# RWKV scan of a two-block model: four lanes of one unit each in place of two lanes of two units

### What is the reference?

```python
def rwkv7_scan(r, w, k, v, kk, a, S):
    """S_t = S_{t-1} (diag(w_t) - kk_t^T (a_t * kk_t)) + v_t^T k_t ;  y_t = S_t r_t."""
    ...
    def step(S, inp):
        rt, wt, kt, vt, kkt, at = inp
        sa = jnp.einsum("bhvk,bhk->bhv", S, -kkt)
        S = S * wt[:, :, None, :] + sa[..., None] * (kkt * at)[:, :, None, :] + vt[..., None] * kt[:, :, None, :]
        return S, jnp.einsum("bhvk,bhk->bhv", S, rt)

    S, ys = lax.scan(step, S, xs)
    return jnp.moveaxis(ys, 0, 2), S
```

### What does the change do?

The lanes become four, one for each unit, and each runs 23 // 4 = 5 slots behind the one before it. The steps, their order within a unit, the slots, the tiles and the waits stay.

```diff
@@ -3056,7 +3056,7 @@
 RW_SLOTS = ["KB", "LK", "C", "LKV", *(f"{kind}{l}" for l in RW_LEVELS for kind in "YDE"), "U", "O", "CT", "S"]
-RW_LATER = len(RW_SLOTS) // 2
+RW_LATER = len(RW_SLOTS) // len(RW_UNITS)
@@ -3076,8 +3076,8 @@
 def rwkv_order(engine):

-    lanes = [(rwkv_slot(engine, it, step) + g * RW_LATER, g, i, it, step) for g in (0, 1) for i, (it, step) in enumerate(rwkv_steps(engine))]
-    return [(it, step, [unit for unit in RW_UNITS if unit[1] == g]) for _, g, _, it, step in sorted(lanes)]
+    lanes = [(rwkv_slot(engine, it, step) + u * RW_LATER, u, i, it, step) for u in range(len(RW_UNITS)) for i, (it, step) in enumerate(rwkv_steps(engine))]
+    return [(it, step, [RW_UNITS[u]]) for _, u, _, it, step in sorted(lanes)]
```

### Where does the old version spend its time?

How to read it: one execution, slowest core, us unless ns; L and a number is a source line. 1 busy time by engine, 2 the same in 40 slices (tenths; PEclk the granted TensorE clock), 3 DMA queues, 4 the chain that set the end, 5 groups by cost and what they waited for, 6 DMA issues and landing times. The chain is left out here.

```text
span 3293.9 us, 65162 instructions
## 1 busy us (share of the span) xinstructions
PE 3056.1 (93%) x25960; PEld 2560.5 (78%) x25960; DVE 2355.5 (72%) x3483; ACT 1777.4 (54%) x2891; POOL 574.8 (17%) x620
## 2 busy tenths in 40 slices
PE   5998889999797999879999999998999999999998
PEld 3774568878673787679977898857888988988987
DVE  5769754467747344577947677554899999999998
ACT  2425343232314554344436444674888878878877
POOL 0007024321100333138223111430000000000000
PEclk8999989999898999989979998998999999999999
DMA  6536224446221000167732888302999999999997
GB/s 222 166 109 20 103 85 152 141 150 202 90 64 26 4 5 4 35 210 267 274 85 77 294 319 299 105 27 72 357 364 355 378 356 360 376 356 362 374 350 269
DMA packets 288982, 647.56 MB, mean 197 GB/s; under 512 B 24621, under 2 KB 145049, under 8 KB 288729
## 3 DMA queue, kind: packets, MB, share of 16 engines
q1 hardware_dynamic: 267849, 568.39, 50.3%
q0 software_dynamic: 20160, 73.41, 6.2%
q10 hardware_dynamic: 720, 2.23, 0.2%
HBM read 641.34 MB, written 1.05 MB: 195 GB/s over the span
## 5 line engine op out<-in xcount | busy, mean ns | idle before, releaser
L5025 DVE TENSOR_TENSOR weights_lo<-raw_ring,weights_hi 128x896 fp32r<-128x896 f32 (+1 forms) x376 | 413.4, 1126 | 48.9 <-ACT weights_hi L4954 39.7
L4954 ACT ACTIVATE weights_hi<-raw_ring 128x896 fp32r<-128x896 f32 (+1 forms) x376 | 366.8, 985 | 89.5 <-PE bank_pair L4901 88.6
L4901 PE MATMUL bank_pair<-weights_hi,expert_x_hi 128*128 128x448 f32 x1024 | 294.6, 369 | 5.1 <-DVE weights_lo L5025 5.1
L4901 PE MATMUL bank_pair<-weights_lo,expert_x_hi 128*128 128x448 f32 x1024 | 291.6, 366 | 0.0
L4901 PE MATMUL bank_pair<-weights_hi,expert_x_lo 128*128 128x448 f32 x1024 | 291.6, 366 | 0.0
L5025 DVE TENSOR_TENSOR weights_lo<-H,weights_hi 128x896 fp32r<-128x896 f32 (+1 forms) x240 | 263.8, 1133 | 21.9 <-ACT weights_hi L4954 14.3
L4954 ACT ACTIVATE weights_hi<-H 128x896 fp32r<-128x896 f32 (+1 forms) x240 | 236.7, 990 | 68.7 <-PE bank_pair L4901 68.7
L2704 DVE SCALAR_TENSOR_TENSOR conv<-bank_pair,vec,conv 128x189 f32<-128x189 f32 (+3 forms) x396 | 138.5, 429 | 147.9 <-ACT conv L2664 147.9
L4901 PEld LDWEIGHTS bank_pair<-weights_hi,expert_x_hi 128*128 128x128 f32 x1024 | 189.4, 188 | 22.0 <-issue 4.8
L4901 PEld LDWEIGHTS bank_pair<-weights_hi,expert_x_lo 128*128 128x128 f32 x1024 | 192.7, 188 | 15.7
L4901 PEld LDWEIGHTS bank_pair<-weights_lo,expert_x_hi 128*128 128x128 f32 x1024 | 192.6, 188 | 15.8
(11 more groups left out here) (803 smaller groups left out, 8120.7 us busy)
## 6 DMA issues: line engine op xcount, KB each, us to landing
raw_ring<-in_moe_w_gate SPq DMA_DIRECT2D x72, 896.0 KB, 6.7
raw_ring<-in_moe_w_up SPq DMA_DIRECT2D x64, 896.0 KB, 7.1
ring_up<-in_ffn_w_up SPq DMA_DIRECT2D x110, 512.0 KB, 4.2
raw_ring<-in_moe_w_down SPq DMA_DIRECT2D x48, 1024.0 KB, 7.3
mod_ring_ada<-in_w_ada POOLq DMA_DIRECT2D x84, 512.0 KB, 6.5
H<-in_moe_w_up SPq DMA_DIRECT2D x48, 896.0 KB, 7.2
ring_down<-in_ffn_w_down SPq DMA_DIRECT2D x66, 512.0 KB, 6.7
H<-in_moe_w_down SPq DMA_DIRECT2D x32, 1024.0 KB, 7.0
```

Source lines behind the costliest of these rows:

```text
L4901: ins = nc.tensor.matmul(banks[half][:, 0:b - a], x, w[:, a:b], start=start and i == 0, stop=stop and i == 2)
L4954: nc.scalar.activation(hi[:, u % CUTS, 0:n].bitcast(F32R), raw_part(u), ACT.Copy).then_inc(cut.sem, 1)
L5025: nc.vector.tensor_tensor(lo[:, u % CUTS, 0:n].bitcast(F32R), raw_part(u)[:, 0:n], hi[:, u % CUTS, 0:n], ALU.subtract).then_inc(parted.sem, 1)
```

### How fast was the old version?

| | before |
|---|---|
| median of 3 runs | 3302.44 us (3286.84 to 3305.99) |
| the profiled execution: its time, its span | 3295.68 us, 3293.9 us |
| TensorE matmul (PE) busy over the span | 3056.1 us (93%) |
| VectorE (DVE) busy | 2355.5 us (72%) |
| ScalarE (ACT) busy | 1777.4 us (54%) |
| GpSimd (POOL) busy | 574.8 us (17%) |
| mean granted TensorE clock, share of full speed | 0.956 |

### What did the forecast say?

TensorE was taken to bound the scan, the only part changed; -8 us for queues, +13.5 for array shape and +3 for ends gave about 8 us more, 3310 us, range 3284 to 3330.

### Faster or slower?

Run time stayed within half a per cent, up by 0.37%.

| | before | after |
|---|---|---|
| median | 3295.51 us (20 runs, 3284.62 to 3305.99) | 3306.63 us (20 runs, 3296.28 to 3316.84) |
| ratio after / before | | 1.0037, 95% interval 1.0026 to 1.0047 |
| scan, first to last matmul start, profiled execution | 306.6 us | 324.2 us |
| idle of TensorE ahead of the scan | 10.2 us | 8.9 us |
| span of the profiled execution | 3293.9 us | 3302.7 us |

The change costs about 11 us (3306.6 - 3295.5), under half a per cent. With 20 runs of the kernel before, its median is 3295.5 us and not the 3302.4 of the first three. The scan of the profiled execution is 17.6 us longer and starts 1.3 us sooner after the work ahead of it.

A forecast was written before the change was run, and what follows sets the result against it.

The forecast's parts named there:

- The ends: Start and end of the scan: last lane 15 slots late, one unit in the outer five slots; 3 us more.
- The visits to 128-wide weights: TensorE's array shape in the scan: 21 visits per chunk for 8, at 0.13 us each; 13.5 us more.
- The waits: TensorE's 19.8 us of idle mid-scan: one unit at a time shortens ScalarE and VectorE queues; 8 us less.
- The other side: Scan: single units each pay stalls a pair shares, the 19.8 us double; 3339 us, slower by over 1%, chance 0.09.

### Why was the prediction right, and where its sum was not?

The forecast was about 8 us more and no change beyond 1%; the kernel became 11 us slower (ratio 1.0037, 1.0026 to 1.0047). The direction and the size hold, but the sum got there by terms that were each mis-sized, and the 3310 us that it gave came near the measured 3306.6 partly by luck: it started from the median of three runs, 3302.4 us, which twenty runs put at 3295.5. **The main cause of the 11 us is the two ends of the scan, which lost about 11 us net and which the prediction put at 3 us; a longer stay at the lower clock, for which the sum had no term, is a part of that loss.**

**The ends.** The scan is four independent units of work whose steps are merged into one order, by lanes that run some places (slots) behind each other. With four lanes the last one begins 15 slots late instead of 11, and for the first and the last five slots a single unit runs. Both kernels cut into the start, the middle in which all four units run, and the end, from where the first unit issues its last step (us, then busy us of PE, PEld, DVE, ACT and POOL with their instructions, granted clock, DMA share, GB/s), before:

```profile
1066.50:1086.60 20.10, 17.76 (x368) 13.70 (x368) 4.95 (x14) 7.53 (x22) 7.49 (x14) 0.73 0.01 2
1086.60:1360.60 274.00, 251.87 (x9244) 222.02 (x9241) 116.63 (x370) 146.80 (x484) 85.33 (x138) 1.00 0.02 5
1360.60:1373.30 12.70, 11.03 (x452) 9.21 (x448) 4.46 (x13) 3.84 (x14) 0.00 (x0) 1.00 0.02 5
```

and after:

```profile
1061.70:1092.40 30.70, 24.52 (x481) 18.95 (x481) 6.67 (x20) 9.23 (x27) 9.28 (x17) 0.58 0.01 2
1092.40:1366.90 274.50, 265.63 (x9005) 222.22 (x9003) 124.92 (x361) 150.32 (x477) 85.20 (x137) 0.99 0.02 4
1366.90:1386.00 19.10, 14.95 (x566) 12.23 (x570) 6.44 (x18) 4.99 (x17) 0.00 (x0) 1.00 0.02 4
```

The start grew from 20.1 to 30.7 us and the end from 12.7 to 19.1, together 17 us; the middle stayed at 274 us. The scan has 720 steps of a unit. The longer ends hold 67 of them in place of 52, and 15 steps take 15 x 0.41 = 6.2 us in the middle (274 us for 668 steps), so the ends lose about 11 us net. A run that undid only them, with the lanes in pairs in the first and the last chunk and single in between, took 3296.8 us, 1.0013 of before (1.0001 to 1.0024): about 4 us of loss in place of 12 by the ratios. The interval of the change, 1.0026 to 1.0047, lies above that of this run, if barely. With the start alone undone it was 1.0029 (1.0016 to 1.0043).

Why was the term 3 us? It was read from the idle time of TensorE in the two ends of the old order (3.2 and 4.1 us), as if the new order could only stretch that a little. A single unit is bound by its own chain, not by TensorE's work. Three rows of the end after the change (start us, us, group, idle before and its releaser) show it:

```profile
1379.78 0.43 PE L3221 MATMUL bank_pair<-e,c 64*64 64x32 f32 x16 [0.99 <-DVE e L3413]
...
1383.93 0.34 PE L3204 MATMUL bank_pair<-rk,Y 64*64 64x64 f32 x8 [0.48 <-ACT c L3350]
...
1385.62 0.34 PE L3204 MATMUL bank_pair<-Y,turned 64*64 64x64 f32 x8 [1.00 <-DVE Y L3430]
```

Each of these steps waits 0.5 to 1.0 us for ScalarE or VectorE, and no other unit's step fills the wait. At the start the granted clock comes on top: it stayed longer at the lower of its two levels (0.50 of full speed, 1.2 GHz). The first stretch of the scan at that level, before:

```profile
1066.60:1077.50 10.90, 9.56 (x140) 7.62 (x142) 1.70 (x4) 2.52 (x6) 6.11 (x12) 0.50 0.01 2
```

and after:

```profile
1061.80:1087.50 25.70, 19.73 (x304) 14.99 (x308) 4.07 (x11) 7.16 (x20) 9.18 (x16) 0.50 0.01 2
```

With products put ahead of the scan the start ran at full clock and took 22.8 us with four lanes and 16.3 with two, so of the 10.6 us that the start had lost 4.1 belong to the clock and 6.5 to single units.

**The clock, which the sum left out.** The page before gives a mean of 0.956, and the first stretch of the scan stood at 0.76; the sum has no term for a change in it. In the profiled executions 10.9 us of the scan ran at the lower level before, and 29.2 after. Among the timed runs of one kernel, 0.001 more of mean granted clock goes with about 2.5 us less. The 20 runs of the change average 0.9550; the runs of the kernel before that were timed beside the experiments average 0.9574 to 0.9581. By that slope 6 to 8 us go with the clock and about 5 us would be left at an equal one; with both ends undone the mean was 0.9570 and about 1 us would be left. These are estimates, which take the clock to cost the same wherever in the kernel it falls.

**The visits to 128-wide weights.** The transposes use 128x128 weights, most other steps 64x64; a visit is a run of transposes between other steps. The count was right (8 in each of eight chunks of steps, 21 after; 66 and 167 in the whole scan), the price half of the true one: 0.13 us in the prediction, about 0.26 in the traces. Four transposes of two units at 0.50 us, which it took as the normal pace, were themselves on the way in; two transposes of one unit between other transposes take 0.22 us, so four take 0.44, and two take 0.36 from a small step to a small step. At 0.26 us the scan's bill for the visits went from 17 to 43 us. The Trainium skill, "TensorEngine Tiling (Array Packing)", under Key Properties, says that changing the tiling mode drains TensorE; the trace agrees in that the way in costs time, with 0.37 us from a small step to transposes against 0.25 to another small step, and does not show what the time goes into.

**The waits.** The prediction credited 8 us to shorter queues on ScalarE and VectorE. Measured as the time beyond the shortest distance that each kind of step shows, TensorE's waits while all four units run fell by about 20 us, and the visible idle from 19.8 to 8.4 us in 260. Visits and waits thus nearly cancelled, at two to three times the size that the prediction gave each: the middle holds 15 steps fewer in the same time, 0.42 us a step in place of 0.41, which is within what two profiles of one order differ by (0.411 and 0.418 for two lanes).

**The two do not add.** A bill by the row is not what an engine gets back. A run with four lanes, two of them moved by one slot, had 53 visits fewer, 14 us at 0.26 each: its waits grew by about 12 us and the kernel took 1.0045 of before (1.0027 to 1.0063), no less than with the change. With the transposes of the inverse replaced by products that change no shape (the inverse's corrections are then left out), four lanes lost 135 visits, 35 us at 0.26, and the scan fell by 10 us; two lanes lost 50 visits, 13 us, and the kernel's time stayed (1.001 of before, 0.999 to 1.0029). What fills the time instead was seen in three forms. One is the chain through ScalarE and VectorE that a unit's next step waits for: the wait for one VectorE sum rose from 2.5 to 9.6 us in the first of these runs. The second is the supply of instructions. When the scan's transposes were made of small products, with 31% more matmuls in all, two lanes took 386.4 us for the scan in place of 306.6; 63 gaps of over 0.6 us between two products of one step, 79 us in all, each ended 1.2 to 1.6 us after the fetch of an instruction block of 16,384 bytes had ended. Two lanes have 7 such gaps before (7 us), 18 without the 50 visits, and 4 with the change, so a part of what the visits took, and of the waits that the change saved, was this supply. The third is the clock: the mean was 0.9550 for two lanes without the 50 visits and 0.9532 for four without the 135, against 0.9580 of the kernel before beside them. At an equal clock, an estimate by the slope above, the first would be about 5 us faster than before and the second about 7 us faster than the change, still well under the 13 and 35 us. How the rest of the 20 us divides between supply and chains was not measured.

**The other side.** The prediction's way to a clear loss, stalls that a pair shares and single units pay each, with 19.8 us of idle doubled, did not come in the middle, where the idle fell. It did come at the ends, where there is no other unit to fill the stall.

**What stays open.** Whether the middle of the new order is slower at all: the run with both ends undone is still 1.0013 of before (1.0001 to 1.0024), its middle in the one profile was 10 us longer than before (0.425 us a step), and middles of one order differ by 4 to 5 us between profiles. The visits may hold a share of the loss: without those of the inverse, four lanes took 1.0027 of before (1.0011 to 1.0043) and two 1.001 (0.999 to 1.0029), 6 us apart in place of 11, but these intervals overlap. No run was made with the end alone undone.

### What carries over to other kernels?

Staggering independent chains doesn't shorten the work; it lengthens the time in which only some of them run, so price the run-in and run-out by the latency of one chain alone (here 0.5 to 1 us of waiting at a step), and by the clock that TensorE is granted there (0.50 for 25.7 us in place of 10.9), before crediting fuller queues in the middle. When gaps and extra costs lie on the same in-order engine beside a chain and an instruction supply that set a floor, don't add them up by the row: taking 35 us of row-priced cost out of the scan shortened it by 10. Look at each run's granted clock before reading a time as "nothing gained". Where steps of two array shapes are merged, the order decides how often the shape changes; count that, and take the price from steps that waited for nothing.

### What did the hardware show unexpectedly?

- The supply of instructions can bound TensorE. With the scan's transposes made of 64x64 products too, 103 blocks of 16,384 bytes were fetched in place of 79, and TensorE stood still for up to 1.9 us between products of one step, each time over 0.6 us until 1.2 to 1.6 us after a block's fetch had ended; total "issue" time ahead of weight loads on the five lines with most of it rose from 23.4 to 89.3 us with 31% more matmuls. The Trainium skill, "Runtime: NRT & Kernel Launch", under Instruction fetch mechanics, has the block of 16 KiB, which the trace shows too, and says that crossing one is mostly hidden; here the measurement decides, and it is not hidden.
- A visit to 128x128 transposes between 64x64 products cost about 0.12 us ahead of them and 0.14 in and behind them, together more than the 0.22 us of a unit's two transposes themselves.
- With one unit at a time the granted clock stayed at 0.50 for the first 25.7 us of the scan, though TensorE was busy for 19.7 of them; with two units side by side it rose after 10.9 us. That early rise need not last: with pairs at both ends and single units between, it rose after 12.1 us, for 3.4 us, and fell again for 6.8 us, so that the mean over the start was 0.58 there too.
